# Indexer key blocks spread over eight column jobs and two DMA queues, fewer early top-k rounds, row rounding behind a barrier

### What does this kernel compute?

```python
mod = silu(c) @ w_ada + b_ada                       # shift, scale, gate
h = rms_norm(x, norm_g) * (1 + scale) + shift
z = h @ w_in                                        # 2048 x 6236 columns, split among heads
# heads C: sparse attention over keys that a small relu indexer chooses
dots  = relu(einsum('bthd,bsd->bths', qi, kidx))    # kidx: 64 wide, 2048 cached (paged) + 4 new
score = einsum('bth,bths->bts', wi, dots)
top_v, top_i = top_k(score, 256)                    # per sample row
s = q @ k[top_i] * HEAD_DIM**-0.5 + bias; o_c = softmax(s) @ v[top_i]
y = x + gate * (concat(o_a*silu(a), o_b*silu(b), o_c*silu(c)) @ w_out)
```

### Which lines change?

- SP issues the 16 loads of four blocks ahead of halves 4, 7, 11 and 15 only, the even groups (blocks 0 to 3, 8 to 11, 16 to 19, 24 to 27). POOL issues the odd groups at its place for column jobs 0, 2, 4 and 6.
- PE takes four blocks in each of column jobs 1 to 8 (turns at k-blocks 1 to 4, products at 9), the sums at k-block 5 of jobs 3, 5, 7, 9; `expd` at k-block 1 of job 0. ACT's copies and DVE's `take_scores` follow.
- DVE does `spread_index` before it waits for half 3, and evacuates the last row job (`vN`) before it waits for half 2.
- 10 early top-k rounds in column jobs 10 to 22; the other 22 are in phase 5, by the same formula.
- ACT's `round_h` and `round_piece(1)` move behind the barrier, into jobs 0 and 1.

```diff
@@ -61,7 +61,7 @@
 NIX = 16
-EARLY_ROUNDS = 14
+EARLY_ROUNDS = 10
 NKR, NVR = 4, 4
@@ -605,7 +605,7 @@
         assert max(ix_slot) < J0
-        early_rounds = [j for j in range(J0 + 6, njobs) if j < normT[0] or (j in normT and (j - normT[0]) % 3 != 2)]
+        early_rounds = [j for j in range(J0 + 10, njobs) if j < normT[0] or (j in normT and (j - normT[0]) % 3 != 2)]
         assert len(early_rounds) == EARLY_ROUNDS
@@ -958,10 +958,10 @@
             for x in range(2 * (njobs - J0)):
-                if 2 <= x < 10:
-                    if x == 2:
+                if x in (4, 7, 11, 15):
+                    if x == 4:
                         sp.wait_ge(m_done, J0)
-                    for n in range(4 * (x - 2), 4 * (x - 2) + 4):
+                    for n in range(8 * ((x - 3) // 4), 8 * ((x - 3) // 4) + 4):
                         indexer_keys(sp, page, n)
@@ -1102,8 +1102,14 @@
             o_wp = O["a_win_p"].rearrange("l b (i p) a h c -> (l b i) p a (h c)", p=P)
+            page = pages_of(pool, [pool.alloc_register(f"value_page{i}") for i in range(NPG)])
             comp = {"kcmp": 0, "vcmp": 1, "kslc": 2, "vslc": 3}
             for j, (kind, b, t, c) in enumerate(jobs):
+                if j - J0 in (0, 2, 4, 6):
+                    if j == J0:
+                        pool.wait_ge(m_done, J0)
+                    for n in range(4 * (j - J0) + 4, 4 * (j - J0) + 8):
+                        indexer_keys(pool, page, n)
                 if kind == "bin" and b == 0:
@@ -1158,7 +1164,6 @@

-            page = pages_of(pool, [pool.alloc_register(f"value_page{i}") for i in range(NPG)])
             after(pool, 4)
@@ -1428,24 +1433,22 @@
                 jj = j - J0
-                if (jj, k) == (0, 8):
+                if (jj, k) == (0, 1):
                     pe.wait_ge(a_free, aux)
...
                     pe.wait_ge(ix_d, 1)
-                if 1 <= jj <= 4 and 1 <= k <= 4:
-                    ix_turn(8 * (jj - 1) + k - 1)
-                if 1 <= jj <= 4 and 7 <= k <= 10:
-                    ix_turn(8 * (jj - 1) + 4 + k - 7)
-                if 1 <= jj <= 4 and k in (6, 12):
-                    ix_mm(8 * (jj - 1) + (0 if k == 6 else 4))
-                if (jj, k) == (5, 1):
+                if 1 <= jj <= 8 and 1 <= k <= 4:
+                    ix_turn(4 * (jj - 1) + k - 1)
+                if 1 <= jj <= 8 and k == 9:
+                    ix_mm(4 * (jj - 1))
+                if jj in (3, 5, 7, 9) and k == 5:
+                    ix_sum((jj - 3) // 2)
+                if (jj, k) == (9, 1):
                     pe.wait_ge(si_ev, 4)
                     mm(bank[6][:, 0:TS], qfi[:, :], kiN[0:ID, :], start=True, stop=True).then_inc(si_ps, 1)
-                if 2 <= jj <= 5 and k == 3:
-                    ix_sum(jj - 2)
-                if (jj, k) == (5, 10):
+                if (jj, k) == (9, 11):
                     ix_sum(4)
@@ -1917,10 +1920,6 @@
                     act.copy(v3(hs, "p (k t) -> p k t", t=TS), hT3[:, :, T:TT]).then_inc(hh_a, 1)
-                if p == NPOS + 2:
-                    round_h(range(8))
-                    round_piece(1)
-                    round_h(range(8, KD))
                 if p in SQ_AT:
@@ -2001,18 +2000,23 @@
                     round_half(half_ahead(j + 1, 0))
-                if j > J0 and j - J0 <= 4:
-                    f = j - J0 - 1
-                    for n in range(8 * f, 8 * f + 8):
+                jj = j - J0
+                if 1 <= jj <= 8:
+                    for n in range(4 * jj - 4, 4 * jj):
                         act.wait_ge(kb_tr, n + 1)
...
                         act.copy(ixT[n % 4][:, :], bank[4 + n % 2][0:ID, :]).then_inc(kb_a, 1)
-                        if n == 8 * f + 1:
-                            round_half(half_ahead(j + 1, 1))
-                    ix_relu(f)
-                elif j == J0 + 5:
+                    round_half(half_ahead(j + 1, 1))
+                if jj in (2, 4, 6, 8):
+                    ix_relu(jj // 2 - 1)
+                elif jj == 9:
                     ix_relu(4)
+                if j == 0:
+                    round_h(range(8))
+                    round_piece(1)
+                elif j == 1:
+                    round_h(range(8, KD))
                 if kind in ROW_KINDS and t == (0 if c > SMALL else QT - 1):
@@ -2027,7 +2031,7 @@
                 hook(j)
-                if not 0 < j - J0 <= 4:
+                if not 1 <= jj <= 8:
                     round_half(half_ahead(j + 1, 1))
@@ -2353,6 +2357,9 @@
             for j, (kind, b, t, c) in enumerate(jobs):
+                jj = j - J0
+                if jj == 0:
+                    spread_index()
                 if j >= 1:
@@ -2381,12 +2388,9 @@
                             link(V.tensor_scalar(maskC[:, MOFF[i]:MOFF[i] + nk], wk[:, 0:nk], MARK, NEG, ALU.not_equal, ALU.mult))
-                jj = j - J0
-                if jj == 0:
-                    spread_index()
-                if 2 <= jj <= 5:
-                    take_scores(jj - 2)
-                if jj == 6:
+                if jj in (3, 5, 7, 9):
+                    take_scores((jj - 3) // 2)
+                if jj == 10:
                     take_scores(4)
@@ -2399,7 +2403,8 @@
                     link(V.memset(bT[:, :], 0.0))
-                rest_half(half_ahead(j + 2, 0))
+                if j != J0 - 1:
+                    rest_half(half_ahead(j + 2, 0))
                 w = width(t)
@@ -2476,6 +2481,8 @@
                         last.then_inc(m_free, 1)
+                if j == J0 - 1:
+                    rest_half(half_ahead(j + 2, 0))
                 if c == SMALL and t >= QT - 1:
```

### What did one profiled run look like?

How to read it: one execution, slowest core, us unless ns; L and a number is a source line. 1 busy time by engine, 2 the same in 40 slices (tenths; PEclk the granted TensorE clock), 3 DMA queues, 4 the chain that set the end, 5 groups by cost and what they waited for, 6 DMA issues and landing times.

```text
span 2104.6 us, 36109 instructions
## 1 busy us (share of the span) xinstructions
PE 1905.7 (91%) x14415; PEld 1620.3 (77%) x14415; DVE 939.8 (45%) x1799; ACT 563.4 (27%) x1117; POOL 183.4 (9%) x338
## 2 busy tenths in 40 slices
PE   5999999999989989578999999889978798869997
PEld 3899999999978878457999999667743333349997
DVE  3122223122442566213888774648758472123331
ACT  2223233124332222123222222034433332231110
POOL 1000000000000001000000000100021043430000
PEclk9999999999989999779999999869999899859999
DMA  8986687724123312243533333650026466672331
GB/s 249 291 223 181 187 241 208 206 90 125 45 66 99 97 59 80 71 130 108 183 110 81 81 102 96 222 186 1 1 80 210 140 218 206 195 218 79 123 123 43
DMA packets 305426, 286.99 MB, mean 136 GB/s; under 512 B 40613, under 2 KB 291990, under 8 KB 303581
## 3 DMA queue, kind: packets, MB, share of 16 engines
q1 hardware_dynamic: 288555, 229.22, 37.6%
q0 software_dynamic: 16704, 55.48, 8.0%
HBM read 268.28 MB, written 29.14 MB: 141 GB/s over the span
## 4 chain that ended last, share of the span: by engine, by line
PE 82%; DMA 4%; DVE 4%; SPq 4%; issue 3%; ACT 1%; ACTq 0%; POOL 0%; POOLq 0%; DVEq 0%
PE bank L1484 6%; PE bank L1486 6%; PE bank L1485 6%; PE bank L1275 6%; PE bank L1277 6%; PE bank L1276 6%; PE bank L1673 5%; PE bank L1809 3%; PE bank L1811 3%; PE bank L1810 3%; PE bank L1525 3%; PE bank L1660 3%; PE bank L1257 3%; PE bank L1526 3%; PE bank L1527 2%
## 5 line engine op out<-in xcount | busy, mean ns | idle before, releaser
L1484 PE MATMUL bank<-h_lo,hw_hi 128*128 128x272 f32 x1024 | 308.4, 301 | 7.6 <-DVE vN L2435 6.7
L1486 PE MATMUL bank<-h_hi,hw_hi 128*128 128x272 f32 x1024 | 298.9, 292 | 0.0
L1485 PE MATMUL bank<-h_hi,hw_lo 128*128 128x272 f32 x1024 | 297.6, 291 | 0.0
L1275 PE MATMUL bank<-w1hi,xl 128*127 128x256 f32 x1024 | 296.5, 290 | 0.0
L1277 PE MATMUL bank<-w1hi,xh 128*127 128x256 f32 x1024 | 289.0, 282 | 0.0
L1276 PE MATMUL bank<-w1lo,xh 128*127 128x256 f32 x1024 | 288.9, 282 | 0.0
L2215 DVE TENSOR_TENSOR xl<-bank,xh 128x512 fp32r<-128x512 f32 x128 | 82.6, 686 | 303.9 <-ACT xh L1881 303.8
L1484 PEld LDWEIGHTS bank<-h_lo,hw_hi 128*128 128x128 f32 x1024 | 195.9, 191 | 19.4 <-issue 11.4
L1485 PEld LDWEIGHTS bank<-h_hi,hw_lo 128*128 128x128 f32 x1024 | 196.2, 192 | 1.5 <-issue 1.0
L1486 PEld LDWEIGHTS bank<-h_hi,hw_hi 128*128 128x128 f32 x1024 | 195.5, 191 | 0.0
L1276 PEld LDWEIGHTS bank<-w1lo,xh 128*127 128x127 f32 x1024 | 193.9, 189 | 0.4
(11 more groups left out here) (405 smaller groups left out, 3438.8 us busy)
## 6 DMA issues: line engine op xcount, KB each, us to landing
wa<-in_w_ada_dram SPq DMA_DIRECT2D x24, 2048.0 KB, 9.0
xnat<-in_cache_a_kv_dram SPq DMA_DIRECT2D x256, 128.0 KB, 4.3
hw_raw<-in_w_in_dram SPq DMA_DIRECT2D x64, 512.0 KB, 3.9
pw_raw<-in_w_in_dram SPq DMA_DIRECT2D x16, 1024.0 KB, 6.8
vr<-in_cache_a_kv_dram POOLq DMA_DIRECT2D x128, 128.0 KB, 3.7
kn<-in_cache_a_kv_dram SPq DMA_DIRECT2D x128, 128.0 KB, 2.3
wo<-in_w_out_dram SPq DMA_DIRECT2D x8, 2048.0 KB, 11.7
w1S<-in_a_cmp_w_dram SPq DMA_DIRECT2D x8, 1024.0 KB, 8.1
```

What stands on the lines that cost most here:

```text
L1275: mm(o, x4l[:, h, s, a:a + NCS], w1hi[:, cols], start=at, stop=False, skip_group_check=True)
L1484: mm(o, wh, hl[:, k, tc], start=(k == 0), stop=False)
L1485: mm(o, wl, hh[:, k, tc], start=False, stop=False)
L1486: last = mm(o, wh, hh[:, k, tc], start=False, stop=(k == KD - 1))
```

### How fast was the old version?

| | us |
|---|---|
| three timed runs | 2109.31, 2113.4, 2112.82 |
| their median | 2112.82 |
| the profiled execution's own time | 2106.33 |
| its span, first to last instruction | 2104.6 |

### What happened to the run time?

The edit saved 2.9% of the run time.

The changed kernel takes 2049.70 us (median of four runs, 2047.08 to 2051.38) against 2111.34 for the kernel before (2109.31 to 2113.4): ratio 0.9707, 95% interval 0.969 to 0.9724. The forecast was 2062 with a range of 2050 to 2079. Direction and mechanism held, the time came out 12 us under the forecast, and the result lies 0.3 us outside the range.

A forecast was written before the change was run, and what follows sets the result against it. SP's slow issue of key loads was taken to hold back weight halves and starve PE. Terms −53.6 (column jobs), +1.9 (rounds) and +1.3 (barrier) sum to −50.4: 2055.9 from the profile, 2062 us from the median, range 2050 to 2079.

The forecast's parts named there:

- The bound: Column jobs: SP's issue time for key loads, not the transfers, delays the weight halves that PE waits on.
- Jobs 0 to 9 after: Column jobs 0 to 9 with the change: 150.3 us of work plus 2.8, 1.4 and 3.1, making 157.6.
- 2.8 for keys and 1.4 for `ixT`: Job 1: PE waits 2.8 us for SP's first key loads, then 1.4 for ACT's copy behind half 4's rounding.
- The 3.1 us for a clock that falls: Column jobs: PE's clock falls after an idle wait, adding 3.1 us.
- the term of 53.6 us: Column jobs 0 to 9: gain of 53.6 us, from 211.2 before to 157.6 after.
- the sum: Whole kernel: −53.6 + 1.9 + 1.3 = −50.4 us, giving 2055.9 from the profiled 2106.3.
- The later rounds: Phase 5: four more top-k rounds cost 1.9 us in the first body; the second body's idle time hides its share.
- The barrier: Barrier and row jobs: PE's long wait moves to job 2, ending 1.8 us earlier; 3.1 of slow clock; net 1.3 slower.
- POOL's blocks were never late: Rival: POOL's key blocks come late for jobs 4, 6 and 8, giving back 24 us: 2086, 7 in 100.
- VectorE holding up GpSimd's issues: Mechanism toward the slower case: VectorE locks GpSimd out of writing descriptors; slower than before had 2 in 100.
- The rounds bound the first body alone: Rival: rounds bind both phase 5 bodies, costing 19.2 us instead of 1.9: 2079, 5 in 100.
- The halves came in time: Rival: halves still come too late in the column jobs, returning 48 of 53.6 us: about 2109, 3 in 100.

The follow-up runs named there:

- after_look: The changed kernel, unedited, run and profiled once more: 2050.64 us, ratio 0.9711 to the kernel before.
- best_copies_first: Changed kernel with ACT's phase signal before rounding, 14 early top-k rounds, and key-block copies before rounding the next job's first half in jobs 1 to 8: 2036.50 us.
- two_queues_four_jobs: Kernel before with halves 2 and 3 first and keys issued by SP and POOL, still eight blocks a job over four jobs: 2051.01 us, ratio 0.9709.
- keys_sp_only: Changed kernel with SP issuing all 32 key blocks, still spread over eight jobs: 2060.21 us, ratio 0.9759 to the kernel before.
- signal_first_rounds14: Changed kernel with ACT's phase signal before the rounding and its barrier wait after it, plus 14 early top-k rounds: 2043.17 us, ratio 0.9688.
- rounds14: Changed kernel with 14 early top-k rounds, in column jobs 10 to 23, leaving 18 for phase 5: 2048.24 us, ratio 0.9705.
- moves_undone: Changed kernel with DVE's two moves (`spread_index` and `vN` ahead of the half waits) undone: 2051.48 us, ratio 0.9716.
- barrier_signal_first: Changed kernel with ACT's rounding after its phase signal but before its own barrier wait: 2044.05 us, ratio 0.9683.

### Why was the prediction right, and where it wasn't?

**The bound.** Right. SP's issue time held the halves back: one queue for the same spread costs 10.5 us more, and two queues without the spread give all of the gain that can be told. The list of waits had named `vN` and `wsel` for 18.3 us; removing only those gives 0.

**Jobs 0 to 9 after.** Forecast 157.6, measured 155.2 (159.4 in `after_look`). The work was 150.0 for 150.3. In job 1 the forecast waits were 2.8 for keys and 1.4 for `ixT`; measured 1.0 and 1.3. The 3.1 us for a clock that falls didn't come: PEclk stayed at 1.00 behind waits of 1.0 to 1.6 us, where before it was at half for 6.8 us with the wait of 2.46. In its place came something the forecast didn't have: it said no waits in jobs 2 to 8, and jobs 5 and 7 wait 1.3 and 1.6 us for ACT's first copy. ACT has just rounded a half on whose landing it stood (SyncE's queue and ACT's timeline of the changed kernel, job 5):

```profile
916.23 17.64 SPq L973 DMA_DIRECT2D hw_raw<-in_w_in_dram  x4
926.20 1.05 ACT L1998 CAST hw_hi<-hw_raw 128x1024 fp32r<-128x1024 f32 x1 [2.12 <-DMA hw_raw<-in_w_in_dram]
927.15 1.06 ACT L2009 COPY ixT<-bank 64x512 f32<-64x512 f32 x2
```

That is half 12, and half 16 in job 7. The prediction looked at the halves 7, 11 and 15, which stand behind SP's batches, and found them in time; it left out the half behind each, though it had seen in job 1 that ACT's copies stand behind the rounding. Half 11 was issued at 916.23 and half 12 at 916.71, and GpSimd issued stores of 272 and 1016 KB at 916.4 and 916.95; half 12 landed 9.5 us after its issue, and half 16 9.4, where the forecast had 4.0. In `best_copies_first` ACT copies first and both waits are gone, but the two halves also landed sooner there.

**Jobs 0 to 9 before.** This is the step that failed: the term of 53.6 us took 211.20 us, one execution, as the price of the starved jobs. Two more gave 217.3 and 217.1, while the jobs 4 to 9 repeated to 0.1 us in the three. The profiled pair measures the term at 56.0; the means of three and two profiles, 215.2 and 157.3, give 57.9, and the single differences run from 51.8 to 62.1. The first profile hid its low value, because the same execution had 5 to 6 us more behind the column jobs than the two others, and the prediction took that stretch for constant. It isn't: over all 14 profiles it took from 761.7 to 768.0 us, and with the forecast 1.9 for the rounds the pair's 768.0 should have become 769.9 and was 766.2. With 1.4 for the rounds and nothing for the barrier the change is worth some 56.5 us by the profiles' means; the medians give 61.6, with the interval 58.3 to 65.4, and those of the `after_look` group 58.9.

**From the sum to the forecast time.** Against the profiled execution the sum was 2055.9, and that of the change took 2050.1. The forecast then stood the sum on the median of three runs, 2112.8. The kernel before gave 2111.3 with a fourth run and 2109.2 over 17 runs of a later group, so 1.5 to 3.6 of the 12 us are that starting point. The mis-sized term is 4.3 of the rest by the means, and the rounds and the barrier at most 1.8. What is left, 3 to 5 us, no profile assigns to a stretch. The range fell short for the same reason: its lower end, 2050, was made from the bounds of the change's own costs (2062 less 7 and 3, which is 2052 and not the 2051 that it names), and had nothing in it for the scatter of the figure they are subtracted from.

**The later rounds.** Forecast +1.9: 60.14 became 62.04 in the profiled pair, and over all profiles it is about 1.4. The second body hid its share, as forecast.

**The barrier.** Forecast +1.3, measured +0.7 in the profiled pair, in both of its parts as described: counted from the load wait at 65 us, PE resumes in job 2 1.6 us earlier (forecast 1.8), and then needs 2.2 more to column job 0 (forecast 3.1), for the slow clock now falls behind the wait. Whether the edit is worth anything can't be told from all profiles together either.

**The rivals.** POOL's blocks were never late: no wait for `ixn` in jobs 2 to 8, with batches of about 13 us inside the 9.6 to 19.3 that the bounds allowed. Nothing here shows VectorE holding up GpSimd's issues either, of which the Trainium skill ("DMA: Bandwidth & Descriptors", SWDGE vs HWDGE vs iDMA) warns for VectorE's 2-port mode; no row says which of VectorE's work ran in that mode. Four pages took 2.3 us to issue beside 71 us of DVE work in jobs 0 to 9, 0.58 each, against 9.58 / 16 = 0.60 in phase 5 before. The rounds bound the first body alone. The halves came in time for PE's own products, which waited for none of them; for ACT's copies two did not.

### What carries over to other kernels?

When a list of waits names small instructions, read the issuing queue in program order before pricing them: here 18 us stood against two instructions that were only the last link, and relieving the queue (`two_queues_four_jobs`) was worth 58.6. Price a starved stretch from several executions, since one can be 6 us off in it and look right in its total; and take the spread of that price into the range. An engine with work that nobody beyond the barrier lacks yet should signal first and do that work before it waits, and an engine that serves two consumers should serve the one that is ready before it stands in front of a load.

### What did the runs show of the hardware that was not expected?

A load of 32 KB by a page number from a register took SP 0.70 us to issue in the changed kernel's first batch and 0.97 in the slowest of `keys_sp_only` (15.59 us for 16), and POOL 0.58, with about 1.1 us on POOL for the next block's table, against a median of 2.4 to 2.5 us from issue to landing (1.7 before): issue, not transfer, filled the queue.

A half of 512 KB landed in a median of 4.8 us in the changed kernel, and in 9.2 to 11.0 us for the halves 12 and 16 in every profile with eight jobs, two queues and ACT's old order, issued 0.5 us behind another half (and, in the changed kernel and `signal_first_rounds14`, within 0.7 us of a store of 1016 KB by GpSimd). In `best_copies_first` it was 5.3 and 5.6.

The clock answers to short waits unevenly. PE was at half clock for 3.4 us at or just after single waits of 2.31 us (`rounds14`), 2.41 and 3.30 (`moves_undone`), 2.62 (`after_look`) and 3.55 (`barrier_signal_first`), and in `keys_sp_only` after one of 1.90 that ended 4.5 us behind one of 1.21. It stayed at 1.00 behind waits of 2.58 (`keys_sp_only`, job 5), 2.40 (`after_look`, job 7) and 2.04 (`moves_undone`, job 1). The length of a wait alone didn't decide it.

The median of the same unchanged kernel moved by some 2 us between groups of runs (2109.2 to 2111.4), and its runs ranged over 13 us (2104.3 to 2117.5), more than any term of this change but the queue's.
